# One weight pair in twelve of each expert multiplied in float32 as it landed

### What does this kernel compute?

```python
def grouped_moe(h, router_w, router_b, w_g, w_u, w_d):
    ...   # gates: 2 of 16 experts per token
    for e in range(N_EXPERTS):
        a = jax.nn.silu(h @ w_g[e]) * (h @ w_u[e])      # (T,1024) @ (1024,512), twice
        y = y + gates[:, e:e + 1] * (a @ w_d[e])        # (T,512) @ (512,1024)
    return y
```

### Which lines change?

Pair 8 of every 12 is left as it landed. For the first 15 turns that is the first gate pair of the next expert; in a layer's last turn it is the first down pair. TensorE multiplies it in float32, with float32 rows in a new tile `xf`, which ScalarE copies from PSUM ahead of the rounded rows. Two products per pair take the place of six. SyncE's wait for a split becomes, for this pair, a wait for TensorE's use of it. ScalarE and VectorE skip the pair, and the rounding of expert pairs gets a semaphore of its own.

```diff
+NATIVE_Q = (8,)
...
+            if name == "pair_used":
+                low.append((name, len(low) + 1))
+                continue
...
-            add_pairs(["lo_pool" if i % PAIRS_EXPERT in POOL_Q else "lo_dve" for i in (q, q + 1)])
+            add_pairs(["pair_used" if i % PAIRS_EXPERT in NATIVE_Q else "lo_dve" for i in (q, q + 1)])
...
+    xf = place("xf", [P, 2, 2, P], F32, r_qk + 12288 + 8 * ROW)
...
+    def hi_at(l, e, q):
+
+        n = sum(1 for i in range(q + 1) if i % PAIRS_EXPERT not in NATIVE_Q)
+        return e * SPLIT_EXPERT + (l * NE * SPLIT_EXPERT + n)
...
+            def native_pair(e, q, bank, src, start, stop):
+
+                place, value = expert_chunk(l, e, q)
+                pe.wait_ge(landed[place], value)
+                for n in range(2):
+                    last = pe.matmul(ps[:, bank, :], xf[:, src, n, :], raw[:, place, n, :], start=start and n == 0, stop=stop and n == 1)
+                last.then_inc(sem("pair_used"), 1)
...
             def up_pair(e, q, k, i):
 
+                if q % PAIRS_EXPERT in NATIVE_Q:
+                    pe.wait_ge(sem("xf_ready"), at("xf_ready", l, 1) + e)
+                    native_pair(e, q, 2 + i // 4, k % 2, i % 4 == 0, i % 4 == 3)
+                    return
...
             def expert_hi(e, q):
 
+                if q % PAIRS_EXPERT in NATIVE_Q:
+                    return
...
             def rows_hi(count, k):
 
                 act.wait_ge(sem("X_acc"), count)
+                act.activation(xf[:, k % 2, :, :].rearrange("p k n -> p (k n)"), ps[:, 0, 0:2 * P], ACT.Copy
+                               ).then_inc(sem("xf_ready"), 1)
...
-                if q % PAIRS_EXPERT in POOL_Q:
+                if q % PAIRS_EXPERT in NATIVE_Q:
                     return
-                dve.wait_ge(sem("hi_done"), used_at(l, e, q))
+                dve.wait_ge(sem("expert_hi"), hi_at(l, e, q))
```

More of the change, by code:

```diff
@@ L59 @@
 PAIRS_EXPERT = 12
-POOL_Q = ()
+NATIVE_Q = (8,)
 HEAD = 8
@@ L187 @@
     pick_ready=NE, idx_acc=NE, idx_ready=NE, pickT_ready=NE, X_acc=NE + 1, xe_hi=NE + 1, xe_ready=NE + 1,
+    xf_ready=NE,
     gathered0=16 * NE // 2, gathered1=16 * NE // 2, silu_done=NE,
@@ L426, in lo_at @@
         name, value = LOW[MOE0[l] + q]
-        per = sum(1 for i in range(PAIRS_EXPERT) if (i in POOL_Q) == (name == "lo_pool"))
+        per = PAIRS_EXPERT if name == "pair_used" else SPLIT_EXPERT
         return name, e * per + value
+    SPLIT_EXPERT = PAIRS_EXPERT - len(NATIVE_Q)
+    def hi_at(l, e, q):
+        n = sum(1 for i in range(q + 1) if i % PAIRS_EXPERT not in NATIVE_Q)
+        return e * SPLIT_EXPERT + (l * NE * SPLIT_EXPERT + n)
     def expert_chunk(l, e, j):
@@ L1130, in down_pair @@
             def down_pair(e, q, i):
+                if q % PAIRS_EXPERT in NATIVE_Q:
+                    pe.wait_ge(sem("xf_ready"), at("xf_ready", l, NE))
+                    native_pair(e, q, 4 + i // 2, 0, i % 2 == 0, i % 2 == 1)
+                    return
                 name, value = lo_at(l, e, q)
@@ L1763, in expert_hi @@
                 act.activation(wxh[:, q % RING_MOE, :, :], raw[:, place, :, :], ACT.Copy
-                               ).then_inc(sem("hi_done"), 1)
+                               ).then_inc(sem("expert_hi"), 1)
             def gate_part(count, pair):
@@ L1810, in expert @@
                     act.wait_ge(sem("pair_used"), used_at(l, NE - 2, HEAD + 11))
+                    act.wait_ge(sem("eT_acc"), at("eT_acc", l, NE))
+                    act.activation(xf[:, 0, :, :].rearrange("p k n -> p (k n)"), ps[:, 0, 0:2 * P], ACT.Copy
+                                   ).then_inc(sem("xf_ready"), 1)
                     act_hi(NE - 1)
@@ L1866, in gpsimd_program, with low_parts @@
     def gpsimd_program(pool):
-        def low_parts(first, end):
+        def low_parts(l, first, end):
             for p in range(first, end):
                 if LOW[p][0] == "lo_pool":
-                    pool.wait_ge(sem("hi_done"), p + 1)
+                    pool.wait_ge(sem("hi_done"), p + 1 - l * NE * PAIRS_EXPERT)
                     pool.tensor_tensor(wl[:, p % RING, :, :], raw[:, PAIR_CHUNK[p] % RAW, :, :],
@@ L1877, in gpsimd_program @@
         for l in range(DEPTH):
-            low_parts(DENSE0[l], MOE0[l])
+            low_parts(l, DENSE0[l], MOE0[l])
             last_row = pool.to_reg(T - 1)
```

### What does the profiler show before the change?

One profiled execution on the slowest core, in us unless ns is written; L12 is line 12 of the kernel. 1 busy time (PEld: TensorE's weight loads), 2 busy tenths in 40 slices (PEclk: granted clock), 3 DMA queues, 4 the chain that ended last, 5 costly groups with the idle time before them and its releaser, 6 DMA issues.

```text
span 1794.7 us, 22142 instructions
## 1 busy us (share of the span) xinstructions
PE 1662.9 (93%) x7979; PEld 1302.0 (73%) x7979; DVE 1148.4 (64%) x1604; ACT 927.1 (52%) x1282; POOL 457.2 (25%) x207
## 2 busy tenths in 40 slices
PE   6999999999998999999969999999999899999996
PEld 2677777777756777778747777787677677777784
DVE  1326637652348998999752364566425699999995
ACT  2344444444346676667534353544433676766671
POOL 1344544344400000000015454434343000100000
PEclk6999999999989999999979999999999999999998
DMA  9753342353578888888736443332534698888881
GB/s 332 230 179 120 97 141 83 94 179 107 176 261 300 302 293 280 289 291 293 262 130 213 127 129 109 114 93 84 182 103 130 233 333 297 294 290 288 276 299 64
DMA packets 194000, 363.26 MB, mean 202 GB/s; under 512 B 17638, under 2 KB 23400, under 8 KB 193900
## 3 DMA queue, kind: packets, MB, share of 16 engines
q1 hardware_dynamic: 169152, 319.03, 53.7%
q10 hardware_dynamic: 20140, 36.51, 5.8%
q0 software_dynamic: 4608, 6.40, 1.1%
HBM read 365.67 MB, written 6.86 MB: 208 GB/s over the span
## 4 chain that ended last, share of the span: by engine, by line
PE 77%; DVE 10%; ACT 5%; DMA 4%; issue 3%; POOL 0%; DVEq 0%; SPq 0%; ACTq 0%
PE ps L561 59%; PE ps L1116 5%; PE ps L570 4%; DMA raw<-w_e_up 2%; DVE wxl L2313 2%; PE ps L594 2%; ACT wxh L1763 2%; PE ps L889 2%; DVE pick L2319 1%; PE ps L917 1%; PE ps L605 1%; PE ps L1096 1%; PE ps L823 1%; DVE uv L2093 1%; ACT wh L1282 1%
## 5 line engine op out<-in xcount | busy, mean ns | idle before, releaser
L1871 POOL TENSOR_TENSOR wl<-raw,wh 128x1024 fp32r<-128x1024 f32 x168 | 408.0, 2432 | 623.9 <-ACT wh L1282 623.6
L1763 ACT ACTIVATE wxh<-raw 128x1024 fp32r<-128x1024 f32 x384 | 405.5, 1060 | 207.2 <-PE ps L561 187.9
L2313 DVE TENSOR_TENSOR wxl<-raw,wxh 128x1024 fp32r<-128x1024 f32 x384 | 465.8, 1223 | 54.7 <-ACT wxh L1763 38.2
L561 PE MATMUL ps<-wxh,xeT 128*128 128x512 f32 x1024 | 358.6, 405 | 4.3 <-issue 3.0
L561 PE MATMUL ps<-wh,hTh 128*128 128x512 f32 x720 | 298.1, 414 | 10.6 <-POOL wl L1871 6.3
L1282 ACT ACTIVATE wh<-raw 128x1024 fp32r<-128x1024 f32 x168 | 176.2, 1055 | 237.6 <-PE ps L561 237.3
L561 PE MATMUL ps<-wh,hTl 128*128 128x512 f32 x720 | 285.8, 397 | 0.0
L561 PE MATMUL ps<-wl,hTh 128*128 128x512 f32 x720 | 285.5, 397 | 0.0
L561 PEld LDWEIGHTS ps<-wxh,xeT 128*128 128x128 f32 x1024 | 196.6, 192 | 46.1 <-issue 4.2
L1885 POOL DMA_INDIRECT xg<-h_rows,slot_index x32 | 48.4, 1513 | 623.4 <-DVE slot_token L2326 582.9
L561 PE MATMUL ps<-wxl,xeT 128*128 128x512 f32 x512 | 203.1, 397 | 0.0
(11 more groups left out here) (242 smaller groups left out, 2219.2 us busy)
## 6 DMA issues: line engine op xcount, KB each, us to landing
raw<-w_e_gate SPq DMA_DIRECT2D x128, 512.0 KB, 5.7
raw<-w_e_up SPq DMA_DIRECT2D x128, 512.0 KB, 5.1
raw<-w_e_down SPq DMA_DIRECT2D x128, 512.0 KB, 5.8
raw<-w_in SPq DMA_DIRECT2D x120, 512.0 KB, 3.8
own<-w_mod ACTq DMA_DIRECT2D x27, 1024.0 KB, 7.9
raw<-w_mod SPq DMA_DIRECT2D x42, 512.0 KB, 4.8
raw<-w_br_b SPq DMA_DIRECT2D x16, 512.0 KB, 4.1
raw<-w_out SPq DMA_DIRECT2D x16, 512.0 KB, 3.7
```

The costliest lines, as they stand in the source:

```text
L561: ins = pe.matmul(out, act_hl[i], w_hl[j], start=start and n == 0, stop=stop and n == 2)
L1763: act.activation(wxh[:, q % RING_MOE, :, :], raw[:, place, :, :], ACT.Copy).then_inc(sem("hi_done"), 1)
L1871: pool.tensor_tensor(wl[:, p % RING, :, :], raw[:, PAIR_CHUNK[p] % RAW, :, :], wh[:, p % RING, :, :].bitcast(F32), ALU.subtract).then_inc( ...
L2313: dve.tensor_tensor(wxl[:, q % RING_MOE, :, :], raw[:, expert_chunk(l, 0, q)[0], :, :], wxh[:, q % RING_MOE, :, :].bitcast(F32), ALU.subtr ...
```

### How fast was the old version?

| what | value |
|---|---|
| median of 3 runs | 1792.26 us (1790.14 to 1793.15) |
| the profiled execution's own time | 1796.52 us |
| span of the profiled execution | 1794.7 us |
| TensorE matmul busy | 1662.9 us, 93% |
| VectorE busy | 1148.4 us, 64% |
| ScalarE busy | 927.1 us, 52% |
| bytes moved | 363.26 MB, mean 202 GB/s |
| mean granted TensorE clock | 0.964 |

### What was expected?

The prediction took the expert stage's waits to run through TensorE, with late in-order loads as what moves. No change from less VectorE and ScalarE work, plus 30 us for some 15 short experts, gave 1822 us, range 1787 to 1845.

### What happened to the run time?

Run time went up by 4.1%.

| | before | after |
|---|---|---|
| median | 1792.70 us (1790.14 to 1801.57, 4 runs) | 1867.90 us (1863.43 to 1872.13, 4 runs) |
| ratio | | 1.041, 95% interval 1.0366 to 1.0453 |
| the profiled execution's own time | 1796.52 us | 1866.93 us |
| its span | 1794.7 us | 1865.1 us |
| mean granted TensorE clock | 0.964 | 0.957 |

The change makes the kernel 4% slower, although VectorE and ScalarE have less to do. SyncE's waits ahead of its loads, in the second expert stage (1440 to 1760 us of after, 1440 to 1700 us of before), say what changed. First the kernel before: the engine that waits, the one it waits for, total us, times, longest us.

The account below looks back on a forecast made before the run.

Parts of the forecast that it names:

- A latency loop, not VectorE's load, makes the gap at each expert's start: Expert stage: TensorE idles near 1 us awaiting rounding, subtraction, scaling and pick; relieving VectorE and ScalarE alone changes nothing.
- The float32 pair takes 1.75 us instead of 1.36 us, hidden in the gap: TensorE's native pair: two recorded instructions of about 0.44 us per float32 product, 0.4 us more per pair, hidden.
- All twelve loads start after the native use, and the last is ready about 21 us later, up to 3 us late: Short expert's in-order loads: twelfth lands at about 21 us, last down pair ends about 17.7 us after native use.
- a steady 333 GB/s: Expert loads: the stage's best rate, 1.57 us per 512 KB load, the first landing after some 3.8 us.
- The long one has room: Long expert interval, 24.8 us between token sums: late loads still fit, so no loss was counted there.
- Some 15 short experts at 2 to 3 us: Late last loads in short expert intervals: 30 to 45 us in all, taken as 30 us.
- The way to the other side: Expert stage: loads keep up, relieved VectorE makes each pick 0.5 us earlier, 32 times: 1777 us; faster given 0.14.

### Why was the prediction right in its cause and wrong in its size?

The main cause, outright: the landing buffer of the native pair (pair 8, left in float32) stays occupied until TensorE has used the pair, where before it was free after the split, some six pairs earlier, as the ring of rounded pairs holds six. SyncE issues loads in order, so all loads behind it wait too. With that one wait, SyncE's for TensorE's use of pair 8, put into the kernel before, and nothing else changed, it took 1869.48 us against 1793.63; with the change kept whole but the buffer freed early by a copy it took 1794.82 us. The change itself took 1867.90 against 1792.70.

Once per expert TensorE does the token sums of a later expert, which need the pick, the table of that expert's rows that VectorE makes behind the split of the last of twelve loads. From one start of token sums to the next takes 19.61 us (short interval) and 25.11 us (long interval, with the combination of two experts' outputs) in turn in the second expert stage of the kernel before, each with an idle gap of about 1 us ahead of the token sums.

- **A latency loop, not VectorE's load, makes the gap at each expert's start: right.** The forecast was that taking one split off VectorE would gain nothing by itself. With the buffer freed early, VectorE still had that split less, and the ratio was 1.0011 (0.9997 to 1.0024); from the end of the last down pair to the token sums it took 4.17 us, against 4.18 before. In that run ScalarE did not gain, as it made a copy in place of the rounding.
- **The float32 pair takes 1.75 us instead of 1.36 us, hidden in the gap: right.** Four recorded instructions took 1.72 us in a chain of waits, 0.43 us each. (The forecast had 0.44 us; the row beside it, 32 instructions busy 15.2 us, gives 0.475.) With the buffer freed early the gap ahead of the token sums shrank from 1.0 to 0.64 us, and the undisturbed intervals stayed at 19.34 and 24.76 us. So a float32 product took 0.86 us, 3.8 times the 0.227 us of a float32r one. The Trainium skill, in "FP8 and Floating Point Precision" (section TensorE Precision Notes), has a true float32 product as four passes through the array; the trace agrees as far as it can.
- **All twelve loads start after the native use, and the last is ready about 21 us later, up to 3 us late: right, and a little short.** In one short interval the native pair was done at about 1536.8 and the rounding of the last load began at 1558.34, 21.6 us later. The way there was another one. The forecast had a steady 333 GB/s. The bursts reached 388 to 401 GB/s over 4 us, but the last load also had to wait for an earlier late load to land (9.18 us) and be split, and then took 7.32 us to land itself. The short intervals grew by 3.3 us in the second stage (22.95 against 19.61).
- **"The long one has room", so the long intervals were put at no loss: this step failed.** The loads did have room there, but each long interval stands behind TensorE's wait of 3.5 to 5.1 us for the pick, and all twelve of these waits were followed by a granted clock of 0.50, 1.2 GHz instead of 2.4, for 3 to 7 us. The 12 products behind one took 5.33 us, against 2.87 us behind a wait filled with idle products. The long intervals grew by 2.3 us (27.36 against 25.11) and fell to 24.76 us when TensorE was kept at work through the wait with 28 idle products. Over the whole kernel little of this came back: with 15 idle products in the wait, which no longer outlast it, the kernel took 1856.67 us, as the short intervals grew by 0.8 us. The Trainium skill describes this in "TensorE: Matmul & The Clock Gate" (section HAM oscillation — how this bites in real kernels): a kernel that waits for data between blocks of products starts each block at half the clock; the granted clock of 0.50 from 1564 to 1568 us agrees.
- **Some 15 short experts at 2 to 3 us: the term was mis-sized, and it was the whole sum.** About 39 us are twelve regular short intervals at 3.1 to 3.3 us, and about 21 are ten long ones at 2.1 to 2.3 us, which the sum left out. Some 15 more, left out as well, come behind the last token sums, 7.5 us in each stage. (About 5 us are gained elsewhere, so that the two profiled spans are 70 us apart.) Behind the last token sums no pick is left to wait for. In the second stage the last late load holds up the scaling of output rows, TensorE waits 2.72 us for it, and the granted clock is 0.50 from 1764 to 1770 us and from 1815 to 1818 us. This tail took 101.2 us after the change and 101.8 with the held buffer alone, against 93.8 before and 95.1 with the buffer freed early. The forecast took 30 us where 75 were lost.
- **The way to the other side, loads that keep up and earlier picks: it did not come.** Even with the loads on time again, after the early copy, picks were not early enough to gain anything, as they still stood behind the last split: with the late loads kept and the pick moved ahead of that split, the short intervals fell to 18.98 us.

### What carries over to other kernels?

When a consumer starts to read a landing buffer directly, ask how much earlier the copy or split in between had freed it: here a saved 1.22 us of VectorE and 1.06 us of ScalarE per expert cost some six pairs of prefetch distance. In an in-order load queue, one buffer held longer delays every load behind it. And when a wait of the product engine grows to several microseconds, count the time behind the wait too, at the lower clock, and look at everything that stands behind the late item in an in-order list, not only at the first thing that waits for it.

### What did the hardware show that was not expected?

In the regular intervals TensorE's granted clock stayed at 1.00 after waits of about 1 us; after every one of those of 3.5 to 5.1 us it was 0.50 for 3 to 7 us. Between the two there was no clean line: in the kernel before, waits of 1.81 us (token sums at 690 us) and 1.45 us (1655 us) were followed by 0.50 for about 3 us, and one of 1.84 us (1610 us) was not. Filling the wait with idle products kept it up, at 0.99 over the second expert stage (1440 to 1760 us) with 28 of them, against 0.94 after the change. The loads moved at up to 401 GB/s over 4 us in a burst behind an idle stretch, where the forecast had gone by 333 GB/s, the best 45 us slice of before. Within a slice the kernel before was as fast for a moment: 389 GB/s from 1657 to 1660 us.
